# Samples' first phase of a hybrid decoder step: another order of gates, state loads, weight casts and the next head pair's key

### What does this kernel compute?

```python
p = h @ w_in
p_shift, z_a, qk_pre, v_b, o_b, i_b, f_b, z_b, gl_a, gl_b = split_cols(p, IN_SIZES)
prev = concatenate([shift0, p_shift[:, :-1]]); ps = p_shift + mu_shift * (prev - p_shift)
r, k, v, wl, al = split_cols(ps, SHIFT_SIZES)
# RWKV-7, per head
a = sigmoid(a0 + al @ w_iclr2); kk = heads(k * k_k)
kk = kk / maximum(sqrt(sum(kk * kk)), 1e-12)
k = k * (1 + (a - 1) * k_a)
S = S * dt - sk (kkt * at)^T + vt kt^T
# mLSTM
conv = conv_b + sum(buf[:, j:j + T] * conv_w[j] for j in range(4)); q_b, k_b = split(silu(conv))
logf = log_sigmoid(f_b + b_f); i_pre = i_b + b_i
b = cumsum(logf); m_t = maximum(max(b_t - b_s + i_s), b + m)     # running maximum
C_new = exp(bL + m - m_new) * C + sum_s ws v_s k_s^T
```

### Which lines change?

In the list of stages, the mLSTM gates ("if") and what follows from their maximum ("g4") move from behind the projections to ahead of the convolution ("cv" to "cs"); the value copy that was the end of "g4" becomes a stage of its own ("vx"). SyncE loads the first S state after piece 9 instead of between pieces 2 and 3, and n and the first C state at "cs". The cast of the gate weights moves from group 5 to group 3, ahead of block 31, and GpSimd's last casts of the prologue are gated on pieces 0, 2, 3 and 4 in place of 0 and 2. In the pairs, r1 and r2 of VectorE are renamed r1d and r2d; the parts of the next pair's key that r1, r1d and r2 compute are made inside the current pair, and the store of S comes at m1.

```diff
--- before.py
+++ after.py
@@ -27,8 +27,8 @@
 W_COLS += [c + 128 * b for c in (2176, 2688, 3712) for b in range(4)]
 W_COLS += [c + 128 * b for c in (4240, 1664, 3200) for b in range(4)]

-CASTS = [(1, 2, 0), (7, 2, 0), (3, 2, 1), (9, 2, 1), (5, 2, 2), (11, 2, 2), (0, 1, 2), (29, 2, 3), (31, 2, 3)] + [(b, 2, 4) for b in range(13, 21, 2)]
-CASTS += [(b, 2, 5) for b in (33, 35, 21, 23, 25, 27)] + [(NBLK, 1, 5)] + [(b, 2, 6) for b in range(37, 69, 2)]
+CASTS = [(1, 2, 0), (7, 2, 0), (3, 2, 1), (9, 2, 1), (5, 2, 2), (11, 2, 2), (0, 1, 2), (29, 2, 3), (NBLK, 1, 3), (31, 2, 3)] + [(b, 2, 4) for b in range(13, 21, 2)]
+CASTS += [(b, 2, 5) for b in (33, 35, 21, 23, 25, 27)] + [(b, 2, 6) for b in range(37, 69, 2)]

 GATES = ((2, 1), (5, 2), (8, 3), (11, 4), (14, 5), (17, 6), (19, 7), (21, 8), (22, 9))
 NF = 5
@@ -1211,7 +1211,7 @@
     tt(v, OA[:], OA[:], rf, ALU.mult).then_inc(*V.put("OA", 0))


-def dve_S_r1(k, hp):
+def dve_S_r1d(k, hp):
     v, m, V, RA, RV, s = k.dve, k.m, k.V, k.RA, k.RV, k.SETS[0]
     k_ = k.PSs[:, 4 + hp, :]
     v.wait_ge(*RA.emptied("a", 0, hp))
@@ -1223,7 +1223,7 @@
     tt(v, s.t1[:], s.kk[:], s.kk[:], ALU.mult).then_inc(*V.put("kk2", 0, hp))


-def dve_S_r2(k, hp):
+def dve_S_r2d(k, hp):
     v, m, V, RA, RV, s = k.dve, k.m, k.V, k.RA, k.RV, k.SETS[0]
     r_, k_ = k.PSs[:, hp, :], k.PSs[:, 4 + hp, :]
     v.wait_ge(*m.at("kki", 0, hp))
@@ -1410,10 +1410,15 @@
     pv3 = pb[:, 0:NCm * 8].rearrange("p (c hp e) -> p c hp e", hp=4, e=2)
     cp(v, k.decsel[0:64, 0:NCm, :], pv3[0:64, :, :, 0])
     cp(v, k.decsel[64:128, 0:NCm, :], pv3[64:128, :, :, 1]).then_inc(*V.frees(RV))
-    v.wait_ge(*RA.emptied("TM", 1, 0))
+    v.wait_ge(*V.last)
+    v.memset(k.st8[:, 0, 3:4], 0.0).then_inc(*V.put("gtok", 0))
+
+
+def dve_S_vx(k):
+    v, V = k.dve, k.V
+    v.wait_ge(*k.RA.emptied("TM", 1, 0))
     v.wait_ge(*V.last)
     cp(v, k.vext[:, :, 0:64], k.TM[:, 1, :].rearrange("p (h i) -> p h i", i=64)).then_inc(*V.put("vext", 0))
-    v.memset(k.st8[:, 0, 3:4], 0.0).then_inc(*V.put("gtok", 0))


 def dve_S_mend(k):
@@ -1573,8 +1578,12 @@
         g.wait_ge(*m.at(f"wf{blk % NF}", blk))
         pool_casts(k, upto)
     g.wait_ge(*m.at("w0", 0))
-    pool_casts(k, 13)
+    pool_casts(k, 12)
     g.wait_ge(*m.at("w2", 2))
+    pool_casts(k, 15)
+    g.wait_ge(*m.at("w0", 3))
+    pool_casts(k, 18)
+    g.wait_ge(*m.at("w1", 4))
     pool_casts(k, 20)


@@ -1687,10 +1696,7 @@

 def sp_S_begin(k):
     sp, m = k.nc.sync, k.m
-    sp_pieces(k, 2)
-    sp.wait_ge(*m.at('ada', 23))
-    sp_S_state(k, "S", 0)
-    sp_pieces(k, 4)
+    sp_pieces(k, 5)
     sp.wait_ge(*m.at('hT', 0))
     sp.dma_start(out=k.hTf2[0:48, 0:1024], in_=k.conv0).then_inc(*m.dma('cv0'))
     sp_pieces(k, 7)
@@ -1712,6 +1718,10 @@
     sp, m = k.nc.sync, k.m
     sp.wait_ge(*m.at('mT8', 0))
     sp.dma_start(out=k.sm_o.rearrange('s h -> h s'), in_=k.mT8[:, 0:16], allow_slow_non_contiguous=True).then_inc(*m.dma('pout'))
+
+
+def sp_S_n0(k):
+    sp, m = k.nc.sync, k.m
     sp.wait_ge(*k.RV.filled("cvs", 2))
     sp.wait_ge(*m.at("sso"))
     sp.dma_start(out=k.XY[0:16, 1024:1536], in_=k.n0.rearrange('s h j -> s (h j)')).then_inc(*m.dma('n0'))
@@ -1735,6 +1745,8 @@
             sp_S_begin(k)
         elif name == "qk":
             sp_pieces(k, 9)
+            k.nc.sync.wait_ge(*k.m.at('ada', 23))
+            sp_S_state(k, "S", 0)
         elif name == "tm" and at[0] == 1:
             sp_pieces(k, 10)
         elif name == "shl":
@@ -1743,15 +1755,20 @@
             sp_S_cvs(k, *at)
         elif name == "g4":
             sp_S_g4(k)
+        elif name == "cs":
+            sp_S_n0(k)
         elif name == "r9" and at[1] and at[0] < 3:
             sp_S_state(k, "S", at[0] + 1)
-        elif name in ("r1", "rend") and at != [0]:
-            sp_S_stored(k, "S", at[0] - 1 if at else 3)
-        elif name in ("m1", "mend"):
-            if at != [0]:
-                sp_S_stored(k, "C", at[0] - 1 if at else 3)
-            if at and at[0] < 3:
+        elif name == "m1":
+            if at[0]:
+                sp_S_stored(k, "S", at[0] - 1)
+                sp_S_stored(k, "C", at[0] - 1)
+            if at[0] < 3:
                 sp_S_state(k, "C", at[0] + 1)
+        elif name == "mend":
+            sp_S_stored(k, "C", 3)
+        elif name == "rend":
+            sp_S_stored(k, "S", 3)
         elif name == "r7" and at[0] == 3:
             sp_pieces(k, 13)
     sp_S_mend(k)
@@ -1760,14 +1777,21 @@

 def sample_order():

-    order = [("sh",), ("vt",), ("r1", 0), ("shl",), ("gates",)]
+    order = [("sh",), ("vt",), ("r1", 0), ("r1d", 0), ("shl",), ("gates",)]
     pairs = []
     for hp in range(4):
-        pairs += [("r1", hp)] if hp else []
-        pairs += [("m1", hp), ("r2", hp), ("m2", hp), ("r3", hp), ("r3b", hp), ("m3", hp, 0), ("r9", hp, 0), ("r4", hp), ("r8k", hp), ("r5", hp), ("m3", hp, 8), ("r9", hp, 8)]
-        pairs += [("r6", hp, 0), ("r6", hp, 1), ("m4", hp), ("r6", hp, 2), ("r7", hp), ("m7", hp), ("r8", hp), ("m5", hp), ("r11", hp), ("r10", hp, 0), ("m6", hp), ("r12", hp), ("r10", hp, 8), ("m8", hp)]
+        pairs += [("m1", hp)]
+        pairs += [("r2", hp), ("r2d", hp)] if hp == 0 else [("r2d", hp)]
+        pairs += [("m2", hp), ("r3", hp), ("r3b", hp), ("m3", hp, 0), ("r9", hp, 0), ("r4", hp), ("r8k", hp), ("r5", hp), ("m3", hp, 8), ("r9", hp, 8)]
+        pairs += [("r6", hp, 0), ("r6", hp, 1), ("m4", hp), ("r6", hp, 2)]
+        pairs += [("r1", hp + 1)] if hp < 3 else []
+        pairs += [("r7", hp), ("m7", hp), ("r8", hp)]
+        pairs += [("r1d", hp + 1)] if hp < 3 else []
+        pairs += [("m5", hp), ("r11", hp)]
+        pairs += [("r2", hp + 1)] if hp < 3 else []
+        pairs += [("r10", hp, 0), ("m6", hp), ("r12", hp), ("r10", hp, 8), ("m8", hp)]
     pairs += [("mend",), ("rend",)]
-    order += [("cv",), ("qk",), ("tap", 0), ("tap", 1), ("cvs", 0), ("tap", 2), ("cvs", 1), ("tap", 3), ("cvs", 2), ("cs",), ("tm", 1), ("tm", 2), ("tm", 3), ("if",), ("g4",)]
+    order += [("if",), ("g4",), ("cv",), ("qk",), ("tap", 0), ("tap", 1), ("cvs", 0), ("tap", 2), ("cvs", 1), ("tap", 3), ("cvs", 2), ("cs",), ("tm", 1), ("vx",), ("tm", 2), ("tm", 3)]
     return order + pairs


@@ -3181,7 +3205,7 @@
...
     for name, *at in k.sorder:
         if name in sample:
             sample[name](k, *at)
```

More of the change, by code:

```diff
@@ L3183, in dve_program @@
     dve_head(k)
-    sample = {"gates": dve_S_gates, "sh": dve_S_sh, "shl": dve_S_shl, "rend": dve_S_rend, "r1": dve_S_r1, "r2": dve_S_r2, "r3": dve_S_r3, "r3b": dve_S_r3b, "r4": dve_S_r4, "r5": dve_S_r5, "r6": dve_S_r6, "r7": dve_S_r7, "r8": dve_S_r8, "r11": dve_S_r11, "r12": dve_S_r12, "cv": dve_S_cv, "qk": dve_S_qk, "cvs": dve_S_cvs, "tap": dve_S_tap, "cs": dve_S_cs, "if": dve_S_if, "g4": dve_S_g4, "mend": dve_S_mend, "m1": dve_S_m1, "m2": dve_S_m2, "m3": dve_S_m3, "m4": dve_S_m4, "m5": dve_S_m5, "m6": dve_S_m6, "m7": dve_S_m7, "m8": dve_S_m8}
+    sample = {"gates": dve_S_gates, "sh": dve_S_sh, "shl": dve_S_shl, "rend": dve_S_rend, "r1d": dve_S_r1d, "r2d": dve_S_r2d, "r3": dve_S_r3, "r3b": dve_S_r3b, "r4": dve_S_r4, "r5": dve_S_r5, "r6": dve_S_r6, "r7": dve_S_r7, "r8": dve_S_r8, "r11": dve_S_r11, "r12": dve_S_r12, "cv": dve_S_cv, "qk": dve_S_qk, "cvs": dve_S_cvs, "tap": dve_S_tap, "cs": dve_S_cs, "if": dve_S_if, "g4": dve_S_g4, "vx": dve_S_vx, "mend": dve_S_mend, "m1": dve_S_m1, "m2": dve_S_m2, "m3": dve_S_m3, "m4": dve_S_m4, "m5": dve_S_m5, "m6": dve_S_m6, "m7": dve_S_m7, "m8": dve_S_m8}
     for name, *at in k.sorder:
```

### Where does the old version spend its time?

How to read it: one execution, slowest core, us unless ns; L and a number is a source line. 1 busy time by engine, 2 the same in 40 slices (tenths; PEclk the granted TensorE clock), 3 DMA queues, 4 the chain that set the end, 5 groups by cost and what they waited for, 6 DMA issues and landing times.

```text
span 1311.9 us, 38803 instructions; the slowest of 8 cores (1301.3 to 1311.9 us)
## 1 busy us (share of the span) xinstructions
PE 1075.9 (82%) x16232; PEld 888.2 (68%) x16232; DVE 914.7 (70%) x1905; ACT 743.5 (57%) x1567; POOL 213.6 (16%) x319
## 2 busy tenths in 40 slices
PE   7992285786754589899999989989989999998966
PEld 7892263565531467678778878878878878877855
DVE  0010134444452398999999999999999999989864
ACT  0000012312331597997877977978978878757542
POOL 0000010455400012112112102101110211211200
PEclk9976586656768688899999999999999999998989
DMA  8998952796515644257576567567567657646555
GB/s 216 237 205 146 131 178 38 104 135 133 162 33 176 220 166 136 91 174 227 154 252 224 162 225 243 173 211 258 186 202 253 185 160 247 198 137 228 180 183 179
DMA packets 134698, 234.49 MB, mean 179 GB/s; under 512 B 42954, under 2 KB 44235, under 8 KB 133964
## 3 DMA queue, kind: packets, MB, share of 16 engines
q1 hardware_dynamic: 130624, 210.68, 51.1%
q0 software_dynamic: 1152, 18.12, 10.8%
q10 hardware_dynamic: 2748, 3.21, 0.8%
HBM read 236.37 MB, written 31.85 MB: 204 GB/s over the span
## 4 chain that ended last, share of the span: by engine, by line
PE 52%; ACT 14%; DMA 13%; DVE 12%; issue 4%; SPq 3%; POOL 1%; DVEq 0%; ACTq 0%
PE pv L171 35%; PE pa L171 17%; DMA sb_stg<-wblk 3%; DMA sb_wr<-wblk 3%; DMA sb_wf<-w_ada 2%; DMA sb_HsR<-S 2%; SPq L1673 2%; ACT L157 2%; ACT sb_NN L157 1%; ACT sb_junk L157 1%; DMA sb_Hs_in<-C 1%; ACT sb_gt L157 1%; ACT sb_sg L157 1%; ACT sb_hTp L157 1%; DMA y<-sb_xp 1%
## 5 line engine op out<-in xcount | busy, mean ns | idle before, releaser
L171 PE MATMUL pv<-sb_hTp,sb_wr 128*128 128x256 bf16 x1984 | 238.6, 275 | 8.3 <-ACT sb_acc L157 3.6
L171 PEld LDWEIGHTS pv<-sb_hTp,sb_wr 128*128 128x128 bf16 x1984 | 191.3, 99 | 40.1 <-issue 5.4
L171 PE MATMUL pa<-sb_hTp,sb_wr 128*128 128x256 bf16 x1152 | 139.4, 276 | 4.9 <-ACT sb_Wp L157 1.3
L171 PEld LDWEIGHTS pa<-sb_hTp,sb_wr 128*128 128x128 bf16 x1152 | 109.8, 99 | 24.4 <-ACT sb_NN L157 2.5
L142 DVE SCALAR_TENSOR_TENSOR sb_acc<-sb_QKr,sb_pconv,sb_acc 128x256 f32<-128x256 f32 x192 | 104.9, 612 | 0.0
L171 PE MATMUL pv<-sb_sT,sb_wf 128*128 128x17 f32 x384 | 79.5, 366 | 5.4 <-DMA sb_wf<-w_ada 4.9
L171 PEld LDWEIGHTS pv<-sb_sT,sb_wf 128*128 128x128 f32 x384 | 79.2, 321 | 5.8 <-DMA sb_wf<-w_ada 5.2
L157 ACT ACT_TABLE_LOAD x62 | 79.5, 1283 | 2.6 <-PEq L3232 1.1
L157 ACT ACTIVATE sb_NN<-pa 128x512 bf16<-128x512 f32 (+1 forms) x110 | 58.6, 547 | 3.3 <-PE pa L171 3.3
L171 PE MATMUL pv<-sb_wr,sb_mg 128*128 128x256 bf16 x512 | 58.3, 273 | 2.0 <-DMA sb_wr<-wblk 2.0
L136 POOL TENSOR_TENSOR sb_Hm<-sb_Ht,sb_pLt 128x260 f32<-128x260 f32 x32 | 25.3, 790 | 208.5 <-DVE sb_Hp L136 208.5
(11 more groups left out here) (567 smaller groups left out, 2853.1 us busy)
## 6 DMA issues: line engine op xcount, KB each, us to landing
sb_wr<-wblk SPq DMA_DIRECT2D x272, 512.0 KB, 4.7
wblk<-wblk_in POOLq DMA_DIRECT2D x34, 512.0 KB, 14.1
sb_stg<-wblk SPq DMA_DIRECT2D x34, 512.0 KB, 7.0
sb_wf<-w_ada SPq DMA_DIRECT2D x24, 512.0 KB, 10.6
sb_xh<-xall SPq DMA_DIRECT2D x16, 512.0 KB, 5.7
sb_xp<-xall SPq DMA_DIRECT2D x16, 512.0 KB, 4.2
y<-sb_xp SPq DMA_DIRECT2D x16, 512.0 KB, 3.6
sb_HsR<-S SPq DMA_DIRECT2D x8, 256.0 KB, 6.6
```

Of the source, the lines that this page charges most:

```text
L171: return self.carry(self.h.matmul(out, **kw))
```

### How fast was the old version?

| | before |
|---|---|
| median of 3 runs (lowest to highest), us | 1319.19 (1317.48 to 1319.96) |
| profiled execution: its time, us | 1312.97 |
| profiled execution: span of its slowest core (core 2), us | 1311.9 |
| spans of the 8 cores, us | 1301.3 to 1311.9 |
| TensorE busy, us (share of the span) | 1075.9 (82%) |
| VectorE, ScalarE, GpSimd busy | 70%, 57%, 16% |

### What happened to the run time?

Run time went down by 1.2%.

The changed kernel takes 1307.69 us (median of 4 runs, 1301.15 to 1311.39) against 1319.58 us (1317.48 to 1325.57) before. The ratio is 0.9876, with a 95% interval of 0.9835 to 0.9916: faster, by about 16 us (11 to 22 by the interval; the two medians lie 11.9 us apart), where 34 us were forecast. In some executions the cores of a die show a lower granted clock and take longer; all ratios and means of spans here leave those out.

What follows compares the result with a forecast made beforehand. The samples' first phase was taken as bound by late weight pieces, not TensorE. The terms 22.7 + 10 - 10 + 6 + 5 gave about 34 us saved, likeliest time 1285 us, range 1266 to 1303.

Steps and rivals of the forecast that it cites:

- The issue of the S load, 22.7 us, goes, and with it some 10 us of the next piece's landing.: Samples' first phase: SyncE's 22.73 us of S load issue goes, plus some 10 of 35.68 us landing, nearly all on the path.
- The last casts are held back, and the projections behind the convolution pay 10 us for it.: Projections behind the convolution: the last casts start later, gated by round trips, and the wait costs about 10 us.
- The first C load is issued ahead of the last projections and hidden, 6 us.: Before the pairs: C load issued before the last projections, hiding most of its 11.01 us, counted as 6 us.
- The next pair's key is ready early, 5 us.: Head pairs: rkr and sg waits, 7.3 and 3.1 us, fall in three of four pairs; counted as 5 us.
- The prompt's sections are untouched.: Prompt: its sections stay the same and start earlier by the sum, about 34 us.
- The strongest way to the other side: Head: gated casts serialize, moved S load blocks SyncE 23 us, pairs start later, time 1328 us; chance of slower 0.07.

### Why was the prediction too high?

The forecast was 34 us from five terms, and the measured gain is 16 us in the time (ratio 0.9876) and 11.4 us in the mean of the cores' spans. The direction and the place were right. The main cause of what was measured is the first S load, which SyncE now issues behind the projections' weights: the kernel before with that move alone reaches 0.9884 (0.9833 to 0.9935), and the changed kernel with the S load put back 0.9963 (0.9934 to 0.9992).

- **The issue of the S load, 22.7 us, goes, and with it some 10 us of the next piece's landing.** For the z_a projection, the one right behind the S load, this was right: it came 32.2 us earlier on the mean of the cores (163.6 to 131.4 us). The step that failed is to take that as a gain of the path (nearly all of it was said to lie on it), with only 10 us coming back. The convolution's projections, which come next, ended 5.7 us earlier (184.1 to 178.4 us), so 26.5 us came back. Up to about 167 us the DMA engines are full either way: between 125 and 170 us their share on core 2 is 0.89 before and 0.95 after. With the S load moved alone, the z_a projection came 27.0 us earlier and the convolution's 12.3 us. The gain is TensorE's work between those two projections, 15.6 us on core 0, which the kernel before did after that landing and which now runs while the convolution's weights come in. A part of it is lost again to TensorE's clock: after the wait for these weights the 64 matmuls of the convolution's projections take 5.9 us with the S load moved alone and 6.0 us with the whole change, on the mean of the cores, and 3.75 us before, where TensorE had been at work (granted clock on core 0: 0.64 and 0.59 in them, against 1.00).
- **What fills the engines are the casts.** From the DMA view of core 0 between 125 and 170 us of the kernel before, then of the changed one (queue, kind: packets, MB, share of 16 engines):

```profile
q0 software_dynamic: 224, 3.18, 60.2%
q1 hardware_dynamic: 2817, 4.70, 39.9%
```

```profile
q0 software_dynamic: 240, 3.67, 73.0%
q1 hardware_dynamic: 1641, 2.79, 23.8%
```

GpSimd's casts are the software queue, the weight pieces the hardware one. Before, the casts take 27.1 us of 45 for 3.18 MB (8.5 us a MB), the other queue 18.0 us for 4.70 MB (3.8 us a MB). A cast's MB are those of bfloat16 that it writes, by the DMAs' 512 KB for two blocks; it reads twice as many of float32, so it is 4.3 us for each MB read. The forecast counted issue times and landings, and never this sum. A kernel with six casts held until the convolution's weights were in shows it from the other side: the convolution's projections ended 16.1 us earlier, the held casts took 39 us in one wait, and pair 0 came 9.9 us later, with a ratio of 0.9932. By the Trainium skill, "DMA: Bandwidth & Descriptors", section "Queues, rings and completion order", each DMA engine takes turns between the queues that have work for it. The trace agrees that they share: a piece issued beside the casts took 33 us and one without them 8.19 us; the turns themselves no run here shows.
- **The last casts are held back, and the projections behind the convolution pay 10 us for it.** On core 2 they went out as three at 115.5 us, three at 139 us and two at 142.4 us; on core 0 the gates opened almost together, six at 121.8 us and two at 125.4 us, since pieces 2, 3 and 4 landed close to one another. There the gating held little back. It held back something else: the list of casts gained the gate weights' one ahead of the convolution's, while the count up to which GpSimd issues them behind piece 0 went from 13 down to 12, so the casts of blocks 17 and 19, which are convolution weights, moved from piece 0's gate to piece 2's, and go out at 121.8 us where the kernel before issues them at 99.7 us (core 0). With the change SyncE waits 5.2 to 14.4 us for casts between 100 and 165 us on every core. In the kernel before, and with the S load moved alone, it waits for none. From core 0 of the changed kernel (us in total, times, longest):

```profile
SPq L1652 <- DMA wblk<-wblk_in: 12.3, 3, 6.6
```

The last projection did come 4.5 us later than before (198.8 to 203.3 us), but not for its casts: the next point has the cause.
- **The first C load is issued ahead of the last projections and hidden, 6 us.** Its wait of 11.01 us went, and pair 0 gained only 1.9 us on the convolution's projections by it. The gate weights, moved forward, became piece 5 and shifted every later piece by one, while the counts at which SyncE loads them were not raised with them; the last projection's piece was thus issued behind the convolution's stores and a C load, at 191 us on core 0. Raising one count by one put it ahead: the last projection came 7.5 us earlier, pair 0 7.7 us earlier, and the ratio was 0.981 (0.9771 to 0.9849). The forecast took this order for a gain alone.
- **The next pair's key is ready early, 5 us.** From pair 0 to pair 3 the change gained 3.5 us. Two of three distances shrank by 2.1 to 2.4 us (38.3 to 35.9 and 38.6 to 36.5 us); the one from pair 1 to pair 2 grew by 1.1 us (39.0 to 40.1 us), as it now waits for its S load. On core 2 that load landed in 31.94 us before and in 32.95 us after; TensorE waited 2.3 us for an S load before and 8.2 us after. Without casts in pair 1 that distance is 36.7 us. The key alone on the kernel before gave 0.997 (0.9936 to 1.0004), which doesn't tell it from nothing; the mean of the cores' spans was 4.2 us lower there.
- **The prompt's sections are untouched.** Right: it begins 11.8 us earlier and the spans are 11.4 us shorter.

The head of the change other than the S load is not a gain as it stands. With the S load late alone, pair 0 begins at 213.3 us; with gates first and the other cast gating on top, at 217.9 us. The misplaced piece accounts for it, 7.7 us; but the convolution's projections are also 6.6 us later (178.4 against 171.8 us), and which part of the change makes these 6.6 us was not tried. The traces name two that are not there with the S load late alone: SyncE's wait for the convolution's casts, behind which the convolution's last piece goes out at 132.9 to 139.0 us on seven cores (129.5 to 136.2 us with the S load late alone), and TensorE's wait of 6.8 to 11.9 us for the gate weights. These are single executions, and the same head differed by 3 to 5 us between two of them.

The strongest way to the other side, moved loads and gated casts that push the pairs out to a time of 1328 us, had a grain of truth. The gated casts do hold SyncE up, by 5.2 to 14.4 us, though at the convolution's weights and not at the last ones. The moved S load blocks SyncE again for 6.6 us on core 0 and 6.8 us on core 2, and not for 23 us.

### What carries over to other kernels?

Where transfers fill the DMA engines, add up their engine time by queue first, casts in HBM above all. Here, a load taken out of the queue's front brought the next consumer forward by its issue time and more, but the path only by the compute that was waiting behind that consumer, less what TensorE's lower clock after the wait cost. After a piece moves in a numbered stream, raise every count that says how far to load: one off by one cost 7.7 us here. Look at all cores before and after, since one slow core hid most of a real gain.

### What did the runs show of the hardware?

A cast from float32 to bfloat16 in HBM occupied the engines for 8.5 us a MB by the queue's own count, 2.2 times what loads of weights and stores on the hardware queue took (3.8 us a MB), on core 0 between 125 and 170 us. These are MB written; for each MB of float32 read it is 4.3 us.

With no casts beside them, S loads of 256 KB in rows of 256 bytes landed in a median of 4.8 us (core 1 without casts in pair 1, 250 to 302 us), and weight pieces of 512 KB in 4.9 us (core 0 of the kernel before, 176 to 200 us): half the bytes in the same time. From the second of these:

```profile
sb_stg<-wblk SPq DMA_DIRECT2D x4, 512.0 KB, 4.9
```

The Trainium skill, "DMA: Bandwidth & Descriptors", section "Specifications", says that transfers under 512 bytes fall short of the line rate. The trace agrees in direction; the S loads had stores and C loads beside them, which no run separates.

With the casts of pair 1 in flight, the S load of pair 2 took 33 us to land on core 2, and TensorE waited 8.2 us for it; the same load in the same place without them kept no engine waiting.

TensorE's granted clock went with what it had done shortly before. The 64 matmuls of the convolution's projections took 3.75 us on every core of the kernel before, where TensorE had worked up to them (core 0: 1.00 from 176 to 180 us, which is 2.4 GHz), and 5.3 to 7.2 us with the change, where on seven cores it had waited for the gate weights, and on all for the engines that work on the gates. On core 7, with 7.1 us, the clock was 0.50 from 160 to 184 us, which is 1.2 GHz.
